# Projection by weight quarters at the start, and another order of tiles in the first half of the output

**Trace summary.** How to read it: one execution, slowest core, us unless ns; L and a number is a source line. 1 busy time by engine, 2 the same in 40 slices (tenths; PEclk the granted TensorE clock), 3 DMA queues, 4 the chain that set the end, 5 groups by cost and what they waited for, 6 DMA issues and landing times.

```text
span 1257.5 us, 17343 instructions; the slowest of 8 cores (1253.1 to 1257.5 us)
## 1 busy us (share of the span) xinstructions
PE 1216.6 (97%) x6088; PEld 574.1 (46%) x6210; DVE 533.4 (42%) x896; ACT 442.2 (35%) x811; POOL 164.1 (13%) x208
## 2 busy tenths in 40 slices
PE   4999999999999999999999999999999999999996
PEld 1444455444444444444444444444444444434443
DVE  2686664456444444443222233232233237222366
ACT  3566622223555455553222222222232222222222
POOL 0000221101011111111001010101010112112021
PEclk9999999999999999999999999999999999999999
DMA  8974399320313040304005249947282669994299
GB/s 194 207 226 134 53 163 155 60 41 3 65 43 62 1 68 1 67 2 67 1 1 84 50 67 179 159 65 129 45 158 38 101 101 153 155 161 60 42 176 259
DMA packets 32757, 119.39 MB, mean 95 GB/s; under 512 B 3296, under 2 KB 9696, under 8 KB 29024
## 3 DMA queue, kind: packets, MB, share of 16 engines
q0 software_dynamic: 22480, 76.03, 38.1%
q1 hardware_dynamic: 10192, 42.25, 13.2%
HBM read 164.93 MB, written 29.36 MB: 155 GB/s over the span
## 4 chain that ended last, share of the span: by engine, by line
PE 90%; DMA 5%; DVE 2%; issue 2%; ACT 1%; SPq 0%; DVEq 0%; POOL 0%; ACTq 0%; POOLq 0%
PE ps L382 89%; DMA arena<-wst 4%; DMA arena<-xT 1%; PE ps L965 1%; DVE arena L479 0%; DVE arena L1258 0%; DVE arena L639 0%; DVE arena L1225 0%; DVE arena L645 0%; PE ps L562 0%; SPq L386 0%; DVE arena L1293 0%; DVE arena L660 0%; ACT L593 0%; ACT arena L612 0%
## 5 line engine op out<-in xcount | busy, mean ns | idle before, releaser
L382 PE MATMUL ps<-arena 128*128 128x512 bf16 (+3 forms) x5800 | 1210.9, 367 | 31.3 <-ACT arena L453 14.4
L382 PEld LDWEIGHTS ps<-arena 128*128 128x128 bf16 x5922 | 561.1, 98 | 665.2 <-issue 42.6
L1225 DVE SCALAR_TENSOR_TENSOR arena<-ps,arena 128x512 f32<-128x512 f32 x128 | 95.7, 750 | 165.4 <-PE ps L382 161.7
L537 ACT ACTIVATE arena<-arena 128x512 bf16<-128x512 f32 x96 | 68.8, 716 | 248.0 <-DVE arena L1114 173.7
L1229 ACT ACTIVATE ps<-arena 128x512 f32<-128x512 f32 x64 | 38.5, 601 | 222.9 <-PE ps L382 144.9
L389 POOL DMA_DIRECT2D arena<-wst x120 | 66.8, 571 | 329.2 <-PE ps L382 299.8
L1108 DVE SCALAR_TENSOR_TENSOR arena<-ps,arena 128x512 f32<-128x512 f32 x32 | 24.0, 751 | 155.4 <-PE ps L382 63.8
L555 POOL TENSOR_TENSOR arena<-arena 128x512 bf16<-128x512 bf16 x28 | 34.7, 1240 | 366.4 <-ACT arena L540 273.1
L593 ACT ACTIVATE arena<-ps 128x512 f32<-128x512 f32 x60 | 35.2, 596 | 125.2 <-PE ps L382 125.0
L639 DVE TENSOR_TENSOR arena<-arena 128x514 f32<-128x514 f32 (+5 forms) x72 | 55.2, 766 | 50.2 <-ACT arena L612 45.2
L540 ACT ACTIVATE arena<-arena 128x512 bf16<-128x512 f32 x96 | 58.8, 613 | 0.0
(11 more groups left out here) (78 smaller groups left out, 425.5 us busy)
## 6 DMA issues: line engine op xcount, KB each, us to landing
arena<-wst POOLq DMA_DIRECT2D x120, 512.0 KB, 13.5
arena<-xT SPq DMA_DIRECT2D x16, 1024.0 KB, 11.3
out<-arena POOLq DMA_DIRECT2D x12, 1024.0 KB, 14.9
arena<-x SPq DMA_DIRECT2D x4, 1024.0 KB, 17.9
out<-arena SPq DMA_DIRECT2D x16, 256.0 KB, 9.1
arena<-memT SPq DMA_DIRECT2D x2, 1024.0 KB, 6.1
arena<-norm_post SPq DMA_DIRECT2D x1, 1024.0 KB, 9.8
arena<-poolw_l POOLq DMA_DIRECT2D x1, 512.0 KB, 7.6
```

The costliest lines, as they stand in the source:

```text
L382: return lambda e: e.matmul(out, lhsT=lhsT, rhs=rhs, start=start, stop=stop)
L537: P.op("act", lambda e: e.activation(out=yT[:, c, tb * 512:(tb + 1) * 512], in_=tmp[ti][:], func=AF.Copy, scale=cp[:, CP_GBR + c:CP_GBR + ...
L1225: P.op("dve", lambda e: e.scalar_tensor_tensor(out=ra, in0=pv, scalar=sc(c), in1=ra, op0=ALU.mult, op1=ALU.add), reads=[bk(b), ("rbr", br) ...
```

**Starting point.**

| what | us |
|---|---|
| three timed runs | 1257.85, 1285.12, 1285.99 |
| the profiled execution's own time | 1259.11 |
| its span on the slowest core | 1257.5 |
| spans of the 8 cores | 1253.1 to 1257.5 |
| TensorE (PE) busy | 1216.6 (97%) |
| VectorE (DVE) busy | 533.4 (42%) |
| ScalarE (ACT) busy | 442.2 (35%) |
| GpSimd (POOL) busy | 164.1 (13%) |
| PE idle behind ACT's squares at the start (L453) | 14.4 |
| PE idle behind a transfer of weights | 5.0 |

**Task.**

```python
def rmsnorm(x, g):
    return x * lax.rsqrt(jnp.mean(x * x, axis=-1, keepdims=True) + EPS) * g

h = rmsnorm(x, norm_pre)                              # 2048 channels
xa, ga, u, vb, gb, q, gc = split_cols(h @ w_in, (1024,) * 7)
k_m, v_m = split_cols(rmsnorm(mem, mem_norm) @ w_kv, (1024, 1024))

ya = pool_mixer(xa, pool_w, pool_scale) * silu(ga)            # branch A, windows 2, 4, 8, 16
yb = spatial_gating(u, vb, ln_g, ln_b, sgu_w, sgu_b) * silu(gb)   # branch B, chunks of 128 tokens
yc = memory_cross_attention(q, k_m, v_m) * silu(gc)           # branch C, 4 heads, 256 memory tokens

y = concat(rmsnorm(ya, g_a), rmsnorm(yb, g_b), rmsnorm(yc, g_c))  # 3072 channels
x = x + rmsnorm(y @ w_out, norm_post)
```

**Patch.** At the start, A0's weights are packed by quarters of k (each holding those k-steps of all four strips) and are loaded at once, without a wait; block 1 of x is issued right behind block 0; 22 matmuls over zeros, into a bank that nobody reads, are put behind the norm of the halo; block 0 is projected quarter by quarter into four banks, with the sums of squares in between. The halo and pooling of block 0 and its two Silu move behind block 1, and each x_norm quarter of block 0 goes one quarter later. In the output stage the order of tiles and weight blocks in the first half is new: from the last matmuls of column group 2 on, a tile takes its remaining four weight blocks in a row, finals come earlier, and the final of the fourth tile (`final(0, 3)`) comes after tile 6's part of group 2. The order of buffers, the tiles of the second half and its tile rows, and the pieces of the copy of x are changed too.

```diff
     ring = at("ring", RG, [128, 8, 16, 128], BF16)
+    ringK = at("ringK", RG, [128, 16, 4, 128], BF16)
...
 
+    kmaj = [True]
+
+    def w_slot(s, k):
+        return ringK[:, k, s, :] if kmaj[0] and s < 4 else ring[:, s, k, :]
+
+    def M_slot(s, ks=range(16)):
+        return Mem(*[(RG + k * KB + s * 256, 256) for k in ks]) if kmaj[0] and s < 4 else M_ring(s)
+
...
     P.op("dve", lambda e: e.memset(ones[:], 1.0), writes=["ones"])
+    P.op("dve", lambda e: e.memset(sqx[1][:, 0:512], 0.0), writes=[M_sqx[1]])
...
     dma_sp(ident[:], ident_d, writes=["ident"], sem="d_c3")
-    load_group(("A", 0), waits=[x0[2]])
+    for pc in range(4):
+        dma_pool(ringK[:, pc * 4:pc * 4 + 4].rearrange("p k s c -> p (k s c)"), w_d[CH[("A", 0, pc)]],
+                 writes=[M_ring(pc)], sem=f"d_w{pc}")
...
     def proj(slot, tb, b, ks=range(16)):
-        P.group("pe", [mm(psb(b), ring[:, slot, k, :], hT[:, k, tb * 512:(tb + 1) * 512], k == 0, k == 15)
-                       for k in ks],
-                reads=[M_ring(slot), M_hT(tb, ks)], writes=[bk(b)])
+        P.group("pe", [mm(psb(b), w, hT[:, k, tb * 512:(tb + 1) * 512], k == 0, k == 15)
+                       for k, w in [(k, w_slot(slot, k)) for k in ks]],
+                reads=[M_slot(slot, ks), M_hT(tb, ks)], writes=[bk(b)])
...
 
-    def gate_evict(tb, dc, b, raw, ts):
-        if raw:
-            P.op("dve", lambda e: e.tensor_tensor(out=tmp[ts + dc][:], in0=psb(b), in1=rst[tb][:], op=ALU.mult),
-                 reads=[bk(b), M_rst[tb]], writes=[M_tmp[ts + dc]])
-            P.op("act", lambda e: e.activation(out=tmp[ts + dc][:], in_=tmp[ts + dc][:], func=AF.Silu),
-                 reads=[M_tmp[ts + dc]], writes=[M_tmp[ts + dc]])
-        else:
-            silu(b, ts + dc)
+    def gate_mul(tb, dc, b, ts):
+        P.op("dve", lambda e: e.tensor_tensor(out=tmp[ts + dc][:], in0=psb(b), in1=rst[tb][:], op=ALU.mult),
+             reads=[bk(b), M_rst[tb]], writes=[M_tmp[ts + dc]])
+
+    def gate_act(i):
+        P.op("act", lambda e: e.activation(out=tmp[i][:], in_=tmp[i][:], func=AF.Silu),
+             reads=[M_tmp[i]], writes=[M_tmp[i]])
...
 
+    x1 = [load_x(1, pc) for pc in range(4)]
+    dma_pool(poolw[:].rearrange("p g c d -> p (g c d)"), poolw_d, writes=[M_T], sem="d_c4", waits=[x1[1]])
+    load_group(("A", 1))
+
     norm_halo()
+    P.group("pe", [mm(psb(7), ones[:], sqx[1][:, 0:512], True, True) for _ in range(22)],
+            reads=[M_sqx[1], "ones"], writes=[bk(7)])
     sq0, sm0 = block_sums(0)
-    for i in range(8):
-        sq0(i)
-        x_raw(0, 2 * i)
-        x_raw(0, 2 * i + 1)
-        if i:
-            sm0(i - 1)
-    sm0(7)
-    x1 = [load_x(1, pc, waits=[wtok[("A", 0, 2)]] if pc == 0 else ()) for pc in range(4)]
-    dma_pool(poolw[:].rearrange("p g c d -> p (g c d)"), poolw_d, writes=[M_T], sem="d_c4", waits=[x1[2]])
-    load_group(("A", 1))
-
+    sq1, sm1 = block_sums(1)
+    bs0 = [bank(True) for _ in range(4)]
+    for pc in range(4):
+        sq0(2 * pc)
+        for k in range(pc * 4, pc * 4 + 4):
+            x_raw(0, k)
+        sq0(2 * pc + 1)
+        for s in range(4):
+            proj(s, 0, bs0[s], range(pc * 4, pc * 4 + 4))
+            if s > 1:
+                sm0(2 * pc + s - 2)
+
+    for k in range(4):
+        x_raw(1, k)
     for s in range(4):
-        b = bank()
-        proj(s, 0, b)
-        if s < 2:
-            a_halo(0, s)
-            xa_evict(0, s, 0, b, True)
-            a_chain(0, s, 0)
-        else:
-            if s == 3:
-                for k in range(4):
-                    x_raw(1, k)
-            gate_evict(0, s - 2, b, True, 0)
-
-    sq1, sm1 = block_sums(1)
+        (xa_evict if s < 2 else gate_mul)(*((0, s, 0, bs0[s], True) if s < 2 else (0, s - 2, bs0[s], 0)))
+    release(*bs0)
     bs = [bank(True) for _ in range(4)]
     for pc in range(4):
         if pc:
             for k in range(pc * 4, pc * 4 + 4):
                 x_raw(1, k, "dve" if k % 4 < 2 else "act")
-            sm1(2 * pc - 2)
-            sm1(2 * pc - 1)
         sq1(2 * pc)
         sq1(2 * pc + 1)
-        for k in range(pc * 4, pc * 4 + 4):
-            x_norm(0, k)
+        for k in range(pc * 4 - 4, pc * 4):
+            if k >= 0:
+                x_norm(0, k)
         for s in range(4):
             proj(s, 1, bs[s], range(pc * 4, pc * 4 + 4))
+            if s > 1:
+                sm1(2 * pc + s - 2)
+    for k in range(12, 16):
+        x_norm(0, k)
     for pc in range(4):
         load_x(2, pc, waits=[wtok[("A", 1, 2)]] if pc == 0 else ())
     for pc in range(2):
         load_x(3, pc)
     P.op("dve", lambda e: e.tensor_scalar(out=poolw[:, 0], in0=poolw[:, 0], scalar1=0.5, scalar2=None,
                                           op0=ALU.mult), reads=[M_T], writes=[M_T])
-    sm1(6)
-    sm1(7)
+    for cc in range(2):
+        a_halo(0, cc)
+        a_chain(0, cc, 0)
...
     unit(1, 0, {0: [C(xa_evict, 0, cc, 1, bs[cc], True) for cc in range(2)] + [gates1],
-                2: N(1, 0, 3), 3: [C(pp, 0, 0)], 4: N(1, 3, 6) + [C(a_chain, 0, cc, 1) for cc in range(2)],
+                2: N(1, 0, 3) + [C(gate_act, i) for i in range(4)], 3: [C(pp, 0, 0)], 4: N(1, 3, 6) + [C(a_chain, 0, cc, 1) for cc in range(2)],
...
     load_group(("A", 2))
+    kmaj[0] = False
...
     stream = [(half, db, br) for half in range(2) for db in range(4) for br in BRO]
-    o_slot = [i % 5 for i in range(12)] + [2, 3, 5, 4, 0, 1, 2, 3, 5, 4, 0, 1]
+    o_slot = [i % 5 for i in range(12)] + [2, 5, 3, 4, 0, 1] * 2
...
 
-    XC = [(0, 7), (7, 10), (14, 16)]
+    XC = [(0, 5), (5, 9), (9, 12)]
...
 
-    ordr = [7, 8, 0, 1, 2, 3, 4, 5, 6]
-
-    T1 = {i: 7 + i for i in range(9)}
+    ordr = [7, 8, 9, 0, 1, 2, 3, 4, 5]
+
+    T1 = {i: 7 + p for p, i in enumerate(ordr)}
 
     def tok_of(half, i):
         return i if half == 0 else T1[i]
+
+    def row_c(i, n=1):
+        return (0, 256, 384, 4 * n) if i == 9 else ((i - 7) * 8, 0, 256, 2 * n)
 
     def row_ap(i, db):
         if i < 7:
             return rows[i][:, db, :]
-        c0 = (i - 7) * 8 + db * 2
-        return yTf[:, c0:c0 + 2, 0:256]
+        c, lo, hi, w = row_c(i)
+        return yTf[:, c + db * w:c + db * w + w, lo:hi]
 
     def row_M(i, db):
         if i < 7:
             return Mem((o_row[i] + db * 2 * KB, 2 * KB))
-        c0 = (i - 7) * 8 + db * 2
-        return Mem(*[(YA + c * 4 * KB, KB) for c in (c0, c0 + 1)])
+        c, lo, hi, w = row_c(i)
+        return Mem(*[(YA + k * 4 * KB + lo * 4, (hi - lo) * 4) for k in range(c + db * w, c + db * w + w)])
 
     def row_full(i):
         if i < 7:
             return rows[i][:].rearrange("p a b -> p (a b)")
-        return yTf[:, (i - 7) * 8:(i - 7) * 8 + 8, 0:256]
+        c, lo, hi, w = row_c(i, 4)
+        return yTf[:, c:c + w, lo:hi]
 
     def asrow(i, ap):
-        return ap if i < 7 else ap.rearrange("p (a b) -> p a b", b=256)
+        return ap if i < 7 else ap.rearrange("p (a b) -> p a b", b=128 if i == 9 else 256)
...
                 fill(1)
+
+    def step(half, db, i, br):
+        o_mm(half, db, i, br)
+        o_evict(half, db, i, br)
...
     by_branch(0, 0, list(range(7)), True)
-    for db in range(1, 3):
-        by_branch(0, db, [0, 1], False)
-        for i in range(2, 5):
-            unit(0, db, i)
-        by_branch(0, db, [5, 6], True)
-    by_branch(0, 3, [0, 1], False)
+    by_branch(0, 1, [0, 1], False)
+    for i in range(2, 5):
+        unit(0, 1, i)
+    by_branch(0, 1, [5, 6], True)
+    for br in (0, 2):
+        for i in range(7):
+            step(0, 2, i, br)
+        load_wo(1)
+    late_cols = [(2, 1), (3, 0), (3, 2), (3, 1)]
+    for db, br in late_cols:
+        for i in range(2):
+            step(0, db, i, br)
     final(0, 0)
-    unit(0, 3, 2)
-    final(0, 1)
-    unit(0, 3, 3)
-    load_wo(1)
-    final(0, 2)
-    unit(0, 3, 4)
-    final(0, 3)
-    unit(0, 3, 5)
-    final(0, 4)
-    unit(0, 3, 6)
-    final(0, 5)
+    for i in range(2, 6):
+        step(0, 2, i, 1)
+        step(0, 3, i, 0)
+        if i < 4:
+            final(0, i - 1)
+        step(0, 3, i, 2)
+        if i == 3:
+            load_wo(1)
+        step(0, 3, i, 1)
+    for db, br in late_cols:
+        step(0, db, 6, br)
+        load_wo(1)
+        if db == 2:
+            final(0, 3)
+        elif br != 1:
+            final(0, 4 + br // 2)
     final(0, 6)
-    load_wo(3)
     for db in range(2):
-        by_branch(1, db, ordr[:2], False)
-        for i in ordr[2:7]:
+        m = 4 - 2 * db
+        by_branch(1, db, ordr[:m], False)
+        for i in ordr[m:7]:
...
     wst = np.empty((NCH, 128, 2048), np.float32)
+    first = [w_in[:, c:c + 128].reshape(4, 4, 128, 128) for c in (C_XA, C_XA + 128, C_GA, C_GA + 128)]
...
             wst[CH[("B", g, 2 * s + 1)]] = _slot(w_in[:, C_U + c:C_U + c + 128])
+    for pc in range(4):
+        wst[CH[("A", 0, pc)]] = np.stack([w[pc].transpose(1, 0, 2) for w in first], axis=2).reshape(128, 2048)
```

(21 more changed lines are left out.)

**Effect.** New time over old: 0.9959, so close to no change.

The kernel after takes 1254.77 us in the median of seven runs (1254.17 us at best). The kernel before took 1257.85, 1261.29 and 1261.79 us in three runs beside them. The ratio is 0.9959 with a 95% interval of 0.9948 to 0.9970: about 5 us faster (0.41%), where 12 us had been forecast.

What follows compares the result with a forecast made beforehand. PE is busy in 97% of the span, so only its waits and lower-clock time can be won; the start is bound by transfers waiting for each other. 1257.9 - 8 (start) - 3.5 (output stage) = about 1246 us, 1238 to 1257 in 8 of 10 cases.

Steps and rivals of the forecast that it cites:

- Output stage: Wait for weights around 1110 us: 4.6 us lost to the wait and the lower clock, 3.5 us taken as won.
- earlier finals that spread stores and weights: Output stage: stores and weights sharing a full queue get spread, given as the reason for winning 3.5 us.
- the term that was mis-sized: Start of the kernel: with both queues open at once, block 0 ends near 34 us, 8 us earlier, carried through.
- the last quarter should land near 30 us: Start, block 0 of x: only a quarter of the matmuls (3.5 us) is left behind it, ending near 34 us.
- 13.3 us for block 0 of x and 14 us for the weights: Start: transfer times of the same bytes at the old rates, from which the last quarter's landing was taken.
- The 42.0 us from which the forecast subtracted: Start, kernel before: end of block 0's last projection matmuls, from which 8 us were to be won.
- strongest case for the other side: Block 1 of x takes the queue from weights, new output order makes PE wait: about 1264 us; no separate chance given.
- The tail: End of the kernel: claimed unchanged, so nothing was added or subtracted for it.

**Why the prediction was right in one term and too large in the other.**

**What moved the time.** The change makes the kernel about 5 us faster (ratio 0.9959), by two causes: PE no longer waits for output weights at the turn of the output stage's halves, and block 0 no longer ends late on half of the cores. In the profiled pair the first is the larger. From a fixed point near 325 us to PE's last matmul the kernel before takes 918.1 us on the mean core, and every kernel with the new output order and the new row takes 914.5 us, on every core: 3.5 us. Branch A's first sum-of-squares matmuls, which stand behind the same work in both kernels, begin 1.3 us sooner (1.9 us without one late core), and a tail longer by 1.3 us cancels that. In a later set of runs on one chip, where each half ran alone, the two were about equal: the new start alone gained 0.16% (2.0 us), the new output stage alone 0.12% (1.5 us), and both together, with one gate later, 0.29% (3.6 us). There the old output stage took 916.4 us over that part and so left only 1.8 us to win. Over all traces those first sum-of-squares matmuls begin at 87.5 us with the old start (two traces) and at 85.2 us with the new one (mean of five), which is 2.3 us. That the gain is 5 us and not 12 is the start's doing: 1.3 to 2.3 us where 8 had been counted.

**Output stage: right in place, the size in part luck.** The forecast took 4.6 us as lost around 1110 us (208 matmuls where 229 fit) and, without saying from what, 3.5 us of it as won. Measured: 3.5 us in the profiled pair, all 50 us of the stretch busy, 233 matmuls; but 1.8 us in the later set. What it gave as the reason, earlier finals that spread stores and weights, was not tested by itself, and it cannot be all. With the second half put back on the old tile rows, earlier finals and all, the kernel took 1259.8 us: PE waited 4.3 to 6.4 us near 1107 us, because ACT had to wait for the store of the first half's last tile to leave row 6, and the stretch cost 7.6 us more. The gain needs the new row. The forecast did not see that the new order would need it.

**Start: the term that was mis-sized, 8 us against 2.3.** The step was "the last quarter should land near 30 us, and only a quarter of the matmuls (3.5 us) is left behind it", so that block 0 ends near 34 us. Measured on the slowest core: it lands at 32.2 us, DVE's conversion and the start of PE take 1.8 us more, and the quarter is 20 matmuls and 4.5 us, because the sums of squares moved in with it. 32.2 + 1.8 + 4.5 = 38.5 us. Against 30 + 3.5 us, 5.0 us were missed: 2.2 are transfer, 1.8 a conversion that was not priced, 1.0 the four extra matmuls.

The transfer was mis-sized by a misreading. The forecast added 13.3 us for block 0 of x and 14 us for the weights. But 13.3 us (2.9 to 16.2 us) is the time to the third of four quarters, the one that released the weights; in the trace before, the fourth was converted from 19.5 us on and had shared the transfers with the weights. With its 3.2 us the same sum gives 2.9 + 16.5 + 14 = 33.4 us instead of 30.2 (an estimate, since the fourth quarter and the first weights overlapped), and 32.2 were measured. The old start was thus less serial than it was taken for, and had less to give.

**The deeper error was the measure of what is won.** The old start worked while the weights came in: its first strip landed at 22.4 to 25.5 us, and PE was done with block 0 15.9 to 18.0 us after that, hardly idle in between. The new one starts sooner but must wait for the last quarter, because each quarter feeds all four strips. Neither can end block 0 before the same 4 MB of x and 4 MB of f32 weights are in. On the mean core the last of these landed at 34.5 us before (33.2 to 36.3) and at 32.6 us after (32.1 to 33.1), so only 1.9 us of transfer were there to be won. PE's timeline of core 7 shows a core that won next to nothing; before, then after:

```profile
22.69 16.32 PE L382 MATMUL ps<-arena 128*128 128x512 bf16 x96 [0.64 <-DMA arena<-wst]
```

```profile
34.40 7.07 PE L391 MATMUL ps<-arena 128*128 128x512 bf16 x32 [1.33 <-DVE arena L487]
```

Before, this run of matmuls holds block 0's projection and ends at 39.0 us (22.69 + 16.32). After, block 0 ends at 38.9 us (34.40 and twenty matmuls of 0.224 us). The 1.0 us by which this core's first sum-of-squares matmuls moved comes from later waits of PE (2.7 us before, 0.8 us after), less 1.0 us for 32 halo matmuls that now stand behind block 0. The 42.0 us from which the forecast subtracted was the end on the slowest core of one execution. Four of its eight cores were like that: their first weights landed at 25.0 to 25.5 us and block 0 ended at about 42.0 to 43.5 us. The other four had them at 22.4 to 22.9 us and ended it at 38.4 to 39.0 us. With the new start all eight end it at 38.5 to 39.5 us. (Where the rows join blocks 0 and 1, these ends are estimates, the end of the joined row less the time of the matmuls of block 1 in it.) So the new start brings the late half of the cores to where the early half already was: on the mean core from about 40.9 to 39.0 us, as much as the transfers end sooner.

**The transfers bind the new start, shown by taking them away.** With three of the four weight loads of the start left out, the last quarter of x landed at 22.5 us, block 0 ended at 32.3 us, branch A's first sum-of-squares matmuls moved by 6.3 us, and the kernel took 1246.0 and 1247.8 us. The rate says the same: x alone moved at 270 to 363 GB/s, casting weights alone at 127 to 173, both together at 225 to 277 (written bytes, in slices of 1.9 us). One after the other, 4.2 MB at 300 and 2.1 MB at 150 GB/s would be 225 GB/s on average, so running them together won little (an estimate from these rates). The Trainium skill (page "DMA: Bandwidth & Descriptors", section "Queues, rings and completion order") says that each DMA engine goes in turn from one queue to another, a packet at a time, when it has work for several. The traces show the sharing, though not the turns: with both queues open a quarter of x lands every 6.2 us or so where it took 3.3 us, and the fourth is converted from 32.2 us on where that was 19.5 us before.

**Nothing large was taken back between the start and branch A's first sums of squares.** The forecast's strongest case for the other side was that block 1 of x, issued early, starves weights. Something like the reverse was seen on one core: pool weights and A1 set out at 41.2 us, the last quarter of block 1 landed at 55.5 us (47.4 to 50.3 us on the other cores), PE waited 4.45 us and then ran at the lower clock until 61.6 us (granted clock 0.68 and 0.62), and the core reached branch A's first sums of squares 5.5 us behind the mean of the others. That those weights held block 1 back is argued and not shown; only one more of 32 cores with this gate had such a wait, of 1.5 us. With those weights held back until block 1 had landed no core had it, but five of eight waited 0.7 to 1.4 us for block 2 of x instead, and the mean did not improve (85.6 us). The late core costs the mean of its trace 0.7 us; it is not where the missing gain went.

**The tail stays open.** It was forecast as unchanged. It was 9.4 us before and 10.7 and 10.9 us in two traces of the new kernel, with DVE waiting up to 7.5 us for a row of x. The 512-byte pieces of the new row are not shown to be the cause: on one chip the tail was 9.3 us with them and 9.75 us without. Nor is it that a core which ends its matmuls sooner only meets the same transfers: with three of four weight loads left out PE's last matmul ended at 1233 us, 6 to 8 us sooner than in the whole change, and the tail was 10.0 us, not longer. That the chip makes the difference was not tested.

**The verdict.** 1254.8 us is inside the range of 1238 to 1257 us, but against its own neighbour the kernel gained 5 us and not 12.

**What to carry to other kernels.**

Before pricing an overlap, write down both floors of the stage in each version: when the last byte lands, and when the consuming engine would end if it never waited. Check which transfer a landing time in the chain belongs to: the one that releases the next step need not be the last. Cutting work by the contraction instead of by output strips starts the engine sooner, but puts a piece of every strip behind the last byte. Look at all cores, and not only at the slowest one of a single execution, before subtracting. When a store order is changed, ask of each buffer at a turn of stages whether its last store is also the last issued: here that one row was worth 7.6 us.

**What the runs showed of the hardware that was not expected.**

- A cast load and a plain load that run together hide little of each other: 225 to 277 GB/s written, against 270 to 363 for x alone and 127 to 173 for casting weights alone. The gap at the old hand-over (48 GB/s) was one slice of 1.9 us, which left little for an overlap to win.
- Cores with the same program and the same start differ by several us in the first 90 us: branch A's first sum-of-squares matmuls began between 85.0 and 90.2 us before, and between 84.9 and 91.2 us after. Before, they fell into two groups: of each pair of neighbours (cores 0 and 1, 2 and 3, 4 and 5, 6 and 7) one had its first weights at 22.4 to 22.9 us, the other at 25.0 to 25.5 us. In the trace of the new output stage alone, with the same old start, three of the four pairs were split like that. With the new start the last quarter landed within 1.0 us on all eight cores.
- The core that was 5.5 us late there ended only 0.5 us behind the next one (1253.3 against 1252.8 us): its tail was 7.9 us where others had 9.7 to 12.4 us. How much PE's end says about the end of the span differs from core to core.
- Behind twenty-two matmuls on zeros, whose weight loads were 0.43 us apart at first and 0.21 us later, the first real quarter ran at the clock's upper level (4.48 us for 20 matmuls) and so did the next ones, though PE idled 1.4 to 2.1 us between quarters on the core shown. No run leaves the zeros out.
- The granted clock of the profile's rows read 1.00 in stretches of the start in which weight loads were 0.43 us apart, the spacing of the lower level; near 60 us, with the same spacing, it read 0.62 to 0.68.
